# Two products per pair take a term's rest and its rounded value in one moving access; VectorE adds the halves and forms all weight sums

**Trace summary.** How to read it: one execution, slowest core, us unless ns; L and a number is a source line. 1 busy time by engine, 2 the same in 40 slices (tenths; PEclk the granted TensorE clock), 3 DMA queues, 4 the chain that set the end, 5 groups by cost and what they waited for, 6 DMA issues and landing times.

```text
span 986.4 us, 16568 instructions
## 1 busy us (share of the span) xinstructions
PE 975.8 (99%) x5932; PEld 876.0 (89%) x5932; DVE 702.0 (71%) x977; ACT 452.5 (46%) x693; POOL 160.3 (16%) x98
## 2 busy tenths in 40 slices
PE   9999999999999999999999999999999999999997
PEld 7889999999888888888888888889999999988887
DVE  5999999999544346678884564499999989943322
ACT  6535444447333235457673343454454444642322
POOL 1013434330011010000000002201333434000101
PEclk9999999999999999999999999999999999999998
DMA  7323424323433354221123343413433332333222
GB/s 229 115 84 91 126 85 123 90 85 90 122 98 90 112 161 118 68 86 55 53 75 92 105 130 92 127 44 86 118 96 106 106 93 78 106 118 101 84 62 86
DMA packets 188871, 98.26 MB, mean 100 GB/s; under 512 B 13512, under 2 KB 186648, under 8 KB 188832
## 3 DMA queue, kind: packets, MB, share of 16 engines
q1 hardware_dynamic: 186864, 94.40, 32.8%
q10 hardware_dynamic: 1968, 3.35, 0.9%
HBM read 95.61 MB, written 2.11 MB: 99 GB/s over the span
## 4 chain that ended last, share of the span: by engine, by line
PE 93%; DVE 4%; issue 1%; DMA 1%; ACTq 0%; ACT 0%; POOLq 0%; POOL 0%; DVEq 0%
PE bank L1582 17%; PE bank L1583 17%; PE bank L1594 16%; PE bank L1683 12%; PE bank L1689 12%; PE bank L1685 12%; PE bank L1904 1%; PE bank L1805 1%; PE bank L1806 1%; PE bank L1810 1%; DVE t_lo L1039 1%; PE bank L1587 1%; DMA y_t<-in_b_gate_dram 1%; DVE w_lo L1035 1%; DVE t_sum L1176 0%
## 5 line engine op out<-in xcount | busy, mean ns | idle before, releaser
L615 ACT ACTIVATE w_hi<-raw 128x1024 fp32r<-128x1024 f32 (+2 forms) x202 | 180.6, 898 | 237.6 <-PE bank L1594 151.2
L1683 PE MATMUL bank<-t_hi,w_hi 128*128 128x256 f32 x1008 | 252.9, 283 | 1.9 <-DVE ua_t L1233 1.0
L1685 PE MATMUL bank<-t_lo,w_hi 128*128 128x256 f32 x1008 | 252.7, 283 | 0.0
L1035 DVE TENSOR_TENSOR w_lo<-raw,w_hi 128x1024 fp32r<-128x1024 f32 (+2 forms) x130 | 138.3, 1068 | 134.1 <-ACT w_hi L615 132.3
L1683 PEld LDWEIGHTS bank<-t_hi,w_hi 128*128 128x128 f32 x1008 | 193.5, 192 | 2.4 <-DVE ua_t L1233 1.2
L1685 PEld LDWEIGHTS bank<-t_lo,w_hi 128*128 128x128 f32 x1008 | 193.5, 192 | 0.2
L1689 PE MATMUL bank<-t_hi,w_lo 128*128 128x256 f32 x1008 | 162.1, 283 | 0.0
L1582 PE MATMUL bank<-a_hi,w_hi 128*128 128x512 f32 (+1 forms) x374 | 140.1, 379 | 0.0
L1583 PE MATMUL bank<-a_lo,w_hi 128*128 128x512 f32 (+1 forms) x374 | 139.4, 377 | 0.0
L1689 PEld LDWEIGHTS bank<-t_hi,w_lo 128*128 128x128 f32 x1008 | 139.1, 192 | 0.2 <-DVE w_lo L1217 0.2
L1538 POOL TENSOR_TENSOR ssum<-ssum,sq 128x512 f32<-128x512 f32 x20 | 31.0, 1552 | 498.4 <-ACT sq L652 498.4
(11 more groups left out here) (248 smaller groups left out, 1441.3 us busy)
## 6 DMA issues: line engine op xcount, KB each, us to landing
raw_b<-in_w_up_dram SPq DMA_DIRECT2D x72, 256.0 KB, 3.7
raw<-in_w_up_dram SPq DMA_DIRECT2D x72, 256.0 KB, 3.6
raw<-in_w_down_dram SPq DMA_DIRECT2D x48, 384.0 KB, 3.0
raw<-in_w_in_dram SPq DMA_DIRECT2D x22, 512.0 KB, 3.7
raw<-in_w_up_dram SPq DMA_DIRECT2D x16, 512.0 KB, 3.9
raw<-in_w_down_dram SPq DMA_DIRECT2D x32, 128.0 KB, 2.2
raw<-in_w_out_dram SPq DMA_DIRECT2D x8, 512.0 KB, 3.4
x_rows<-in_x_dram SPq DMA_DIRECT2D x4, 512.0 KB, 6.4
```

Source lines behind the costliest of these rows:

```text
L615: return nc.scalar.activation(dst, src, ACT.Copy, scale=scale)
L1035: vec.tensor_tensor(w_lo[:, s, 0:nk, :], raw[:, s, 0:nk, :], w_hi[:, s, 0:nk, :].bitcast(F32), ALU.subtract).then_inc(w_lo_ready, 1)
L1683: nc.tensor.matmul(out_ap, w_hi[:, slot, at_ + k, :], hi[:, k, :], start=first and k == 0, stop=False, skip_group_check=not first)
L1685: nc.tensor.matmul(out_ap, w_hi[:, slot, at_ + k, :], lo_[:, k, :], start=False, stop=False, skip_group_check=not first)
```

**Timings so far.**

| | us |
|---|---|
| median of 3 | 988.29 |
| profiled execution | 988.21 |
| its span | 986.4 |
| TensorE busy | 975.8 (99%) |
| weight loads busy | 876.0 (89%) |
| VectorE busy | 702.0 (71%) |
| ScalarE busy | 452.5 (46%) |
| GpSimd busy | 160.3 (16%) |

**Reference program.**

```python
x = x + 0.5 * _swiglu(_rms(x, g_ffn1), w_up1, w_down1)       # x: 512 x 1024, w_up: 1024 x 5632
h = _rms(x, g_mix); z = h @ w_in                             # window attention, Fourier mixing, gates
x = x + (gate_a * y_a + gate_b * y_b) @ w_out
x = x + 0.5 * _swiglu(_rms(x, g_ffn2), w_up2, w_down2)
return _rms(x, g_final)

def _swiglu(h, w_up, w_down):
    gate, up = jnp.split(h @ w_up, 2, axis=-1)
    return (jax.nn.silu(gate) * up) @ w_down
```

**Modification.** The product of P1 and that added to it for C11 run through a new function: for each weight tile one multiplication takes the rest (left half) and the rounded value (right half) of the activations as one access of 2 x 256 columns into the whole bank. ScalarE copies the left half, VectorE adds the right one. For this the tiles of rests and rounded values lie in one tensor. GpSimd's s2 and s4 go to VectorE. In the first half, the splits of granules 3 and 4 go ahead of the norm's factors.

```diff
 X_SCALAR = [..., ("w", 1), ("s", 0), ("s", 1), ("s", 2), ("s", 3),
-            ("w", 2), ("d", 0), ("w", 3)]
+            ("w", 2), ("w", 3), ("w", 4), ("d", 0), ("w", 5)]
 X_VECTOR = [..., ("v", 0), ("w", 2),
-            ("d", 0), ("w", 3)]
+            ("w", 3), ("w", 4), ("d", 0), ("w", 5)]
...
+        t_both, _, _ = place("t_both", [P, 2, (act_at - h_at) // (HALF * 4), HALF], F32R, h_at)
+        t_lo, t_hi = (t_both[:, i, 0:7 * HK, :].rearrange("p (t k) n -> p t k n", k=HK) for i in range(2))
...
-                copy(p1_t[:, q % 2, :], banks[W_X[q % 2]][:, 0:HALF]).then_inc(p1_ready, 1)
+                copy(p1_t[:, q % 2, :], banks[W_X[q % 2]][:, 0:HALF]).then_inc(p1_copied, 1)
...
+            def second_product(r, q, it=0):
+                act.wait_ge(c11_done, PAIRS * r + q + 1 + 2 * it)
...
+                copy(gate_t[q % 2][:, 0:HALF], banks[W_X[q % 2]][:, 0:HALF]).then_inc(c11_copied, 1)
...
                 group_hi(r, q, G3, it)
+                second_product(r, q, it)
+                group_hi(r, q + 1, G1, it)
                 silu_c11(r, q, it)
-                group_hi(r, q + 1, G1, it)
...
+            def sums_of_sums(r, q, it=0):
...
+                vec.tensor_tensor(s2, a22, s3, ALU.subtract).then_inc(s2_ready, 1)
+                dve.wait_ge(s2_ready, PAIRS * r + q + 1 + 2 * it)
+                vec.tensor_tensor(blk[:, pair_slot(r, G3), 0:HK, :], a12, s2, ALU.subtract).then_inc(s4_ready, 1)
...
+            def p1(r, q, it=0):
+                dve.wait_ge(p1_copied, PAIRS * r + q + 1 + 2 * it)
+                vec.tensor_tensor(p1_t[:, q % 2, :], banks[W_X[q % 2]][:, HALF:SEQ], p1_t[:, q % 2, :],
+                                  ALU.add).then_inc(p1_ready, 1)
+            def c11(r, q, it=0):
+                dve.wait_ge(c11_copied, PAIRS * r + q + 1 + 2 * it)
+                vec.tensor_tensor(gate_t[q % 2][:, 0:HALF], banks[W_X[q % 2]][:, HALF:SEQ], gate_t[q % 2][:, 0:HALF],
+                                  ALU.add).then_inc(c11_added, 1)
...
                     c2(r, q - 1, it)
                     sums(r, q + 1, it)
+                    p1(r, q, it)
+                    sums_of_sums(r, q + 1, it)
                     group_lo(r, q, G2, it)
                     u2(r, q, it)
                     c12(r, q - 1, it)
                     group_lo(r, q + 1, G0, it)
+                c11(r, q, it)
                 group_lo(r, q, G3, it)
...
-                    for q in range(VECTOR_SUMS, PAIRS):
...
-                        nc.gpsimd.tensor_tensor(s2, a22, s3, ALU.subtract).then_inc(s2_ready, 1)
-                        pool.wait_ge(s2_ready, PAIRS * r + q + 1)
-                        nc.gpsimd.tensor_tensor(blk[:, pair_slot(r, G3), 0:HK, :], a12, s2,
-                                                ALU.subtract).then_inc(s4_ready, 1)
...
+            def joined(r, q, it, group, t, bank, first=True):
+                slot, both = pair_slot(r, group), halves(bank)
...
+                for k in range(HK - 1):
+                    nc.tensor.matmul(both, w_hi[:, slot, k, :], t_both[:, :, HK * t + k, :], start=first and k == 0,
+                                     stop=False, skip_group_check=not first)
+                pe.wait_ge(w_lo_ready, ready)
+                for k in range(HK):
+                    nc.tensor.matmul(both[:, 1, :], w_lo[:, slot, k, :], t_hi[:, t, k, :], start=False, stop=False,
+                                     skip_group_check=not first)
+                return nc.tensor.matmul(both, w_hi[:, slot, HK - 1, :], t_both[:, :, HK * t + HK - 1, :], start=False,
+                                        stop=True, skip_group_check=not first)
...
-                    pe.wait_ge(c11_read, PAIRS * r + q - 1 + 2 * it)
-                product(r, q, it, G0, 0, T_B11, x_ap).then_inc(p1_done, 1)
+                    pe.wait_ge(c11_added, PAIRS * r + q - 1 + 2 * it)
+                joined(r, q, it, G0, T_B11, x_ap).then_inc(p1_done, 1)
...
-                product(r, q, it, G1, 0, T_B21, x_ap, first=False).then_inc(c11_done, 1)
+                joined(r, q, it, G1, T_B21, x_ap, first=False).then_inc(c11_done, 1)
```

More of the change, by code:

```diff
@@ L46 @@
 DIRECT = 4
-VECTOR_SUMS = 2
 PAIRS = FK - DIRECT
@@ L117 @@
 X_SCALAR = [("h", 0), ("w", 0), ("h", 1), ("c", 0), ("h", 2), ("h", 3), ("h", 4), ("h", 5), ("h", 6), ("h", 7),
-            ("w", 1), ("s", 0), ("s", 1), ("s", 2), ("s", 3), ("w", 2), ("d", 0), ("w", 3)]
+            ("w", 1), ("s", 0), ("s", 1), ("s", 2), ("s", 3), ("w", 2), ("w", 3), ("w", 4), ("d", 0), ("w", 5)]
 X_VECTOR = [("h", 0), ("w", 0), ("x", 0), ("h", 1), ("h", 2), ("h", 3), ("h", 4), ("h", 5), ("h", 6), ("h", 7),
             ("x", 6), ("w", 1), ("x", 1), ("x", 2), ("x", 3), ("x", 4), ("x", 5), ("x", 7), ("v", 0), ("w", 2),
-            ("d", 0), ("w", 3)]
+            ("w", 3), ("w", 4), ("d", 0), ("w", 5)]
 NREL = 2 * WINDOW + 1
@@ L297, in build @@
         xT, _, _ = place("xT", [P, DK * SEQ], F32)
[L298 to L301, removed]
         raw, _, _ = place("raw", [P, SLOTS, DK, P], F32)
@@ L327, in build @@
         rows = y_t
+        h_hi, h_at, _ = place("h_hi", [P, DK * SEQ], F32R)
+        h_lo, _, _ = place("h_lo", [P, DK * SEQ], F32R)
+        t_sum, _, _ = place("t_sum", [P, 8, HK, HALF], F32, h_at)
         ident, _, _ = place("ident", [P, P], F32)
@@ L338, in build @@
         hf_lo, _, _ = place("hf_lo", [P, DK * SEQ], F32R, hf_at + DK * SEQ * 4)
-        t_hi, _, t_size = place("t_hi", [P, 7, HK, HALF], F32R, act_at)
+        t_both, _, _ = place("t_both", [P, 2, (act_at - h_at) // (HALF * 4), HALF], F32R, h_at)
+        assert (act_at - h_at) % (HALF * 4) == 0 and h_at % TILE_AT == 0
+        t_lo, t_hi = (t_both[:, i, 0:7 * HK, :].rearrange("p (t k) n -> p t k n", k=HK) for i in range(2))
+        t_size = 7 * HK * HALF * 4
         raw_b, _, raw_size = place("raw_b", [P, SLOTS, DK, P], F32, act_at + t_size)
@@ L439, in build @@
         p1_done, p1_ready, c11_done, c11_read = sem("p1_done"), sem("p1_ready"), sem("c11_done"), sem("c11_read")
+        p1_copied, c11_copied, c11_added = sem("p1_copied"), sem("c11_copied"), sem("c11_added")
         u2_ready, u3_ready, z_read, c12_ready = sem("u2_ready"), sem("u3_ready"), sem("z_read"), sem("c12_ready")
@@ L718, in direct_pairs @@
             def direct_pairs(r):
-                direct_hi(r, 4)
                 if r == 1:
+                    direct_hi(r, 4)
                     diagonal_hi(NORM_FFN2)
-                direct_hi(r, 5)
+                    direct_hi(r, 5)
                 silu(r, 0)
@@ L771, in first_product @@
                     act.wait_ge(u3_ready, PAIRS * r + q - 1 + 2 * it)
-                copy(p1_t[:, q % 2, :], banks[W_X[q % 2]][:, 0:HALF]).then_inc(p1_ready, 1)
-            def silu_c11(r, q, it=0):
+                copy(p1_t[:, q % 2, :], banks[W_X[q % 2]][:, 0:HALF]).then_inc(p1_copied, 1)
+            def second_product(r, q, it=0):
                 act.wait_ge(c11_done, PAIRS * r + q + 1 + 2 * it)
@@ L780, in silu_c11 @@
                     act.wait_ge(win_ready, PAIRS * r + q - 1 + 2 * it)
-                nc.scalar.activation(gate_t[q % 2][:, 0:HALF], banks[W_X[q % 2]][:, 0:HALF],
+                copy(gate_t[q % 2][:, 0:HALF], banks[W_X[q % 2]][:, 0:HALF]).then_inc(c11_copied, 1)
+            def silu_c11(r, q, it=0):
+                act.wait_ge(c11_added, PAIRS * r + q + 1 + 2 * it)
+                nc.scalar.activation(gate_t[q % 2][:, 0:HALF], gate_t[q % 2][:, 0:HALF],
                                      ACT.Silu).then_inc(c11_read, 1)
@@ L827, in last_pair @@
                 a_rounded(r, CONV[3])
+                second_product(r, q)
+                split_hi(g + 1)
                 silu_c11(r, q)
-                split_hi(g + 1)
                 for i in (4, 5, 6):
@@ L1126, in direct_pairs @@
                     mean(nrm)
-                direct_lo(r, 4)
-                if r == 1:
+                    direct_lo(r, 4)
                     diagonal(nrm)
-                else:
-                    direct_lo(r, 5)
                 factors(nrm)
@@ L1145, in direct_pairs @@
                 sums(r, 0)
+                sums_of_sums(r, 0)
                 direct_lo(r, 6)
@@ L1163, in direct_pairs @@
                 sums(r, 1)
+                sums_of_sums(r, 1)
                 up(r, 3)
                 group_lo(r, 0, G2)
+                p1(r, 0)
+                t_rest(r, T_3)
                 u2(r, 0)
-                t_rest(r, T_3)
                 group_lo(r, 1, G0)
@@ L1202, in sums @@
                 vec.tensor_tensor(s13[:, 0:HK, :], a21, a22, ALU.add).then_inc(s13_ready, 1)
[L1203 to L1208, removed]
+            def sums_of_sums(r, q, it=0):
+                blk = pair_raw[q % 2]
+                a12, a22 = blk[:, pair_slot(r, G1), 0:HK, :], blk[:, pair_slot(r, G1), HK:DK, :]
+                s2, s3 = blk[:, pair_slot(r, G0), HK:DK, :], blk[:, pair_slot(r, G2), HK:DK, :]
+                dve.wait_ge(s13_ready, 2 * (PAIRS * r + q) + 1 + 4 * it)
```

(30 more changed lines are left out.)

**Outcome.** The edit cost 0.83% of the run time.

The changed kernel takes 996.72 us (median of 4, 995.11 to 997.04) against 988.23 us before on the same chip: a ratio of 1.0083, 95% interval 1.007 to 1.0095. It is slower by 8.5 us; the forecast was 983.3 us, 5 us faster. The profiled execution took 996.47 us, its span is 994.4 us.

What follows compares the result with a forecast made beforehand. The prediction took TensorE to bound the kernel in the pair frames: 988.3 us less 4.0 for the joined accesses and 1.0 for VectorE's waits filled by earlier splits and the like gives 983.3 us, range 981.5 to 986.3.

Steps and rivals of the forecast that it cites:

- ScalarE's added copy fits in its idle time: Pair frames: the copy that the change adds on ScalarE was to fit in that engine's idle time; no size given.
- The joined access, 4.0 us: TensorE, pair frames: 8 joins per frame save 0.014 us each, 0.11 us per frame, 4.0 us in 36 frames.
- The price of 0.224 us for 512 columns: TensorE: time per 512-column multiplication, from 223 in 50.00 us, set against 2 x 0.119 us for two of 256.
- VectorE fits in the repeated frame: Pair frames: 9.1 us plus 2.0 added, 1.5 back from GpSimd, about 9.6 us against TensorE's 9.9: tight, but fits.
- Earlier splits give back 1 us: Before the frames: splits pulled ahead fill VectorE's wait for the row factors; that and like waits give back about 1 us.
- The rival named in the prediction: Pair frames: VectorE's small dependent additions don't pack, a frame takes 10.3 us, 11 us more, 999 us; chance of slower 0.12.

**Why the prediction was wrong.**

The forecast was a gain of 5 us: 4.0 us from the joined accesses and 1.0 us from earlier splits, with ScalarE's added copy fitting in idle time and VectorE's added work fitting under TensorE's frame. The kernel became 8.5 us slower.

**Main cause.** In the last pair frame of each half, where the down product follows, VectorE's fixed order has the addition of C11's halves ahead of the remainders that the down product needs, while ScalarE's fixed order has the copy that feeds it behind a silu and four roundings. VectorE stands still for 3.90 us, about 2.9 us of them with the next remainder ready to be formed, everything behind is late, and TensorE waits 2.7 us in both halves for a remainder of a (the input of the down product). In the profiled execution the wait in the first half was followed by 6.1 us at half clock, which by the spacing of the multiplications cost about 2.9 us. Moving that one addition behind the third remainder of a, with no work removed, brought the kernel from 996.7 to 990.9 us; moving ScalarE's copy ahead instead brought it to 990.5 us. So it is the order of the two engines, shown from both sides, and it is worth about 6 us.

The page "TensorE: Matmul & The Clock Gate" of the Trainium skill (section on the architectural detail of the array) states that the queues of ScalarE and VectorE are strictly first in, first out. The trace agrees: VectorE idles 3.90 us before an addition while the remainder behind it could have started 3 us sooner.

**The step that failed** was "ScalarE's added copy fits in its idle time". That held for the repeated frame, from which it was read, and not for the last one, which has its own order on both engines: there the copy came 5.1 us after the last multiplication of its product was issued, and VectorE stood 3.90 us for it. The prediction costed busy time per frame and never walked the chain from product to copy to addition to remainder through the last frame.

**The joined access, 4.0 us:** mechanism right, size half as large again as what was measured. A frame fell from 10.08 to 10.00 us, and cutting the joined accesses in two again cost 2.7 us. The price of 0.224 us for 512 columns came from another stage; here one costs 0.233 us (three from 127.26 to 127.96 us).

**VectorE fits in the repeated frame:** right, and so was its size, 9.6 us per frame. It is busy 28.91 us of 30.00, still waits 0.15 us per frame for TensorE, and its remainders fell from 2.31 and 1.65 to 1.22 us without GpSimd. The page "SBUF — State Buffer" of the Trainium skill (section on who interferes with whom) states that a VectorE operation with both inputs in SBUF contends with GpSimd's reads for a shared port; the trace agrees, by these durations.

**Earlier splits give back 1 us:** wrong in sum; no run takes the earlier splits out alone. VectorE had the row factors 1.8 us sooner (27.12 against 28.94 us), but the first frame began only 0.1 us sooner, and P1, which ScalarE alone had made ready before, now passes through VectorE, where its addition stood behind two sums of sums, a reading and a remainder: TensorE waited 2.5 us there in the first half. With that addition moved ahead, and C11's moved back too, the kernel took 989.5 us. TensorE's waits at the start of the frames were then 1.5 us in the first half, where they had been 1.9 before the change, so some of the forecast gain did come; but there were 1.5 us in the second half too, where there had been none.

**The last part.** In the last frame P1's addition also waited 1.22 us for its copy, ahead of a remainder that was ready. With it behind that remainder as well the kernel took 987.2 us, and TensorE's waits of 1.0 us for a later remainder of a were gone. The three moved additions together took off 9.5 us, more than the loss of 8.5; 987.2 us is 1.2 us or 0.12% below the kernel before. Of the join's 2.7 us about 1.2 are left: 1.1 us go into TensorE's waits for VectorE at the starts of the two stretches of frames, 2.9 us against 1.9 before, and the rest is open. The rival named in the prediction, VectorE's small additions not packing so that a frame takes 10.3 us, is not what happened: the frame got shorter, 10.00 us. (The 10.3 us are not worked out from the rows that the prediction names.) Its price, 999 us, came close to the measured time by chance.

**What to carry to other kernels.**

When a value that one engine made comes to need two, follow it through the fixed order of both in every place where the schedule differs: the repeated body, the first round, the last round. A busy share with room in it says nothing of a wait in order; look at what stands behind the new instruction and who needs that next. An addition that waits for another engine belongs behind the work that is already ready, and what is ready can differ from place to place: P1's addition, moved ahead in the first frame, gained 0.8 us in the first half, and in the second, where it stood 1.94 us for its copy, it lost 1.0 us.

**What the runs showed of the hardware.**

Equal waits of TensorE did not have equal consequences. After 2.73 us at 242 us the granted clock fell to 0.50 (1.2 GHz) until about 248 us; after 2.74 us at 861 us, in the same execution, it stayed at 1.00. A wait of 2.5 us at the start of the frames left the clock at 1.00 in the profiled executions of the changed kernel and of the one with VectorE's addition of C11 moved. It was followed by 0.50 in those with ScalarE's copy moved instead and with the joined accesses cut in two again; in the first of these the next mark came 1.7 us later. What decides it is not seen in these runs. Thirteen waits of 1.0 to 1.5 us in the seven profiles were not followed by a drop.
